# Reordering loads, stores, query products and tap groups in a two-layer diffusion backbone step

### What does this kernel compute?

```python
for i in range(DEPTH):
    sh1, sc1, g1, sh2, sc2, g2 = modulation(cond, ada_w[i], ada_b[i])   # silu(cond) @ w + b
    h = x * (1 + sc1) + sh1
    if i == 0:
        q, k, v = split(h @ w_qkv)             # 16 query heads, 4 key heads of 64
        # prompts: softmax over the 256 own keys and the sink; k, v are outputs too
        # samples: 2-D rotary on q and k; keys are a window of +-128 tokens, 256 context keys, the sink
        o = attention(q, k, v, sink) @ w_o
    else:
        a, gate = split(h @ pw1 + b)
        u = depthwise_conv31(a * sigmoid(gate)) + dw_b
        o = silu(layer_norm(u)) @ pw2 + b
    x = layer_norm(ALPHA * x + g1 * o)
    x = layer_norm(ALPHA * x + g2 * (square(relu((x * (1 + sc2) + sh2) @ w1 + b1)) @ w2 + b2))
```

### What was edited?

Five things change. (1) The loads of two modulation pieces are held until the last sample tile is prepared. (2) The stores of prompt keys and values are issued by ScalarE, not SyncE. (3) Section B begins with the key products of the sample tiles, and the halo products come after; prompt attention steps come every 0.7 main steps, not 1.05. (4) Of the 24 sample query products 12 (the halves m = 4 to 7) move to section C, between the value products and the first MLP products, where 8 empty steps were; they get rotary buffers of their own. In sample units the first attention-sum products come 3.5 to 2 steps behind the scores, not 2. (5) Two steps of other work are put ahead of the taps and after each group of them.

```diff
 def attn(s, first, per):
...
+    for k, (u, i) in enumerate(KEYS[s]):
+        behind = max(3.5 - 0.5 * i, 2) if s == 1 else 2
+        at = first + (k + behind) * per
+        plan.append((first + k * per, ("sc", s, k)))
+        plan.append((at, ("pv", s, k)))
...
         main.append(("sec", "T"))
+        other(2)
         for g in range(2):
-            for part in range(5):
+            for part in range(len(TAP_PARTS)):
                 main.append(("tap", s, o, g, part))
                 other(gap)
+            other(2)
         main.append(("sec", "D"))
...
-    main = [("rk", "halo", m) for m in range(2)] + [("v", 1, b) for b in (0, 1, 10, 11)]
-    main += [("rk", t, m) for t in range(3) for m in range(2)] + [("rq", t, m) for h in range(2) for t in range(3) for m in range(4 * h, 4 * h + 4)]
-    adas = [(2 + 4 * i, ("ada", 0, 2 + i // 2, i % 2)) for i in range(8)]
-    o += [("sec", "B")] + merge(main, attn(0, 1, 1.05), adas)
+    main = [("rk", t, m) for t in range(3) for m in range(2)]
+    main += [("rk", "halo", m) for m in range(2)] + [("v", 1, b) for b in (0, 1, 10, 11)]
+    main += [("rq", t, m) for t in range(3) for m in range(4)]
+    adas = [(4 + 2.5 * i, ("ada", 0, 2 + i // 2, i % 2)) for i in range(8)]
+    o += [("sec", "B")] + merge(main, attn(0, 1, 0.7), adas)
...
-    main = linear(0, "wo") + [("v", 1, b) for b in range(2, 10)] + b0[0][:8] + [("idle",)] * 8 + b0[0][8:] + b0[1] + b0[2]
+    main = linear(0, "wo")
+    late = [("rq", t, m) for t in range(3) for m in range(4, 8)]
+    main += [x for i in range(4) for x in (("v", 1, 2 + 2 * i), ("v", 1, 3 + 2 * i), late[i])]
+    main += [x for i in range(8) for x in (b0[0][i], late[4 + i])] + b0[0][8:] + b0[1] + b0[2]
...
-    plans += [attn(1, 24, 0.87), [(42, ("sec", "C2"))]]
+    plans += [attn(1, 28, 0.87), [(42, ("sec", "C2"))]]
...
+HOLD = {"ada0_2a": ("preph",), "ada0_2b": ("preph",)}
...
+        if p in HOLD:
+            n = max(n, steps.index(HOLD[p]))
...
-                    q.wait_ge(rope_set, ("rq", 2, 7))
+                    q.wait_ge(rope_set, ("rq", 2, 4 * jp + 3))
...
+                if step == ("v", 0, 7):
+                    q.wait_ge(k_copy, ("k", 0, 1, 1))
+                    act.dma_start(out=kPo, in_=KOUT).then_inc(*k_out.on("k", 16))
+                    q.wait_ge(v_copy, ("v", 0, 7))
+                    act.dma_start(out=vPo, in_=VOUT).then_inc(*v_out.on("v", 16))
...
+                if no == 0:
+                    q.wait_ge(prep_h, ("halo", 7))
...
+                if s == 1:
+
+                    q.wait_ge(rope_mm, ("rq", min((qcol + nqw - 1) // 352, 2), 7))
...
-        q.wait_ge(k_copy, ("k", 0, 1, 1))
-        sp.dma_start(out=kPo, in_=KOUT).then_inc(*k_out.on("k", 16))
-        q.wait_ge(v_copy, ("v", 0, 7))
-        sp.dma_start(out=vPo, in_=VOUT).then_inc(*v_out.on("v", 16))
```

More of the change, by code:

```diff
@@ L172, in attn @@
 def attn(s, first, per):
[L174 to L184, removed]
+    plan = []
+    for k, (u, i) in enumerate(KEYS[s]):
[3 more added lines that the diff above has]
+        plan.append((at, ("pv", s, k)))
+        if i == len(UNITS[s][u][2]) - 1:
+            plan.append((at, ("den", s, u)))
+            plan.append((at + 0.95 * per, ("ao", s, u)))
     return plan
@@ L406, in build_program @@
     DEN = view(X0 + 8192, [2, 512], F32)
-    RT = [[view(X0 + 12288 + i * 2048, [512], F32) for i in range(2)], [view(31232, [352], F32), view(X0 + 61440, [352], F32)]]
+    RT = [[view(X0 + 12288 + i * 2048, [512], F32) for i in range(2)], [view(31232, [352], F32), view(X0 + 61440, [352], F32)],
+          [view(X0 + 64000, [352], F32), view(X0 + 54336, [352], F32)]]
     HT = [view(X0 + 12288 + i * 2048, [512], F32) for i in range(3)]
@@ L462, in build_program @@
     ROPES = [x for x in STEPS if x[0] in ("rk", "rq")]
-    ROPE_BUF = {x: 0 if x[1] == "halo" else n % 2 for n, x in enumerate(ROPES)}
-    ROPE_PREV = {x: next((y for y in reversed(ROPES[:n]) if ROPE_BUF[y] == ROPE_BUF[x]), None) for n, x in enumerate(ROPES)}
+    ROPE_BUF = {x: 0 if x[1] == "halo" else n % 2 + (2 if x[0] == "rq" and x[2] >= 4 else 0) for n, x in enumerate(ROPES)}
+    ROPE_BUF = {x: {3: 1}.get(i, i) for x, i in ROPE_BUF.items()}
+    ROPE_PREV = {x: next((y for y in reversed(ROPES[:n]) if ROPE_BUF[y] == ROPE_BUF[x]), ("rk", "halo", 1) if ROPE_BUF[x] == 2 else None) for n, x in enumerate(ROPES)}
     made = {}
@@ L781, in act_program @@
                     else:
-                        q.wait_ge(rope_set, ROPES[-1])
+                        q.wait_ge(rope_set, ("rq", 2, 3))
                     act.activation(HT[no % 3][:, 0:tw], ps[:, b, 0:tw], AF.Relu, bias=vcol(f"b1_{l}", f * 8 + m)).then_inc(*relu_set.on(step))
```

### What did one profiled run look like?

One profiled execution on the slowest core, in us unless ns is written; L12 is line 12 of the kernel. 1 busy time (PEld: TensorE's weight loads), 2 busy tenths in 40 slices (PEclk: granted clock), 3 DMA queues, 4 the chain that ended last, 5 costly groups with the idle time before them and its releaser, 6 DMA issues.

```text
span 1692.6 us, 33167 instructions; the slowest of 8 cores (1678.6 to 1692.6 us)
## 1 busy us (share of the span) xinstructions
PE 1525.2 (90%) x12360; PEld 753.4 (45%) x12360; DVE 694.3 (41%) x1257; ACT 780.9 (46%) x1281; POOL 311.8 (18%) x479
## 2 busy tenths in 40 slices
PE   0869996898989999998979999999998999999995
PEld 0424342233324545645545456455444444444444
DVE  0227655343444666420242564431141645422216
ACT  0446545545451457224326274823343455842255
POOL 1017741000000434100101142400000133100001
PEclk9979997999999999999999999999999999999998
DMA  9966730225826337934143332425324253554402
GB/s 169 224 192 113 128 61 15 51 45 94 137 51 152 60 67 125 154 72 76 27 77 60 67 73 54 74 50 88 66 51 77 51 96 57 126 121 75 75 1 100
DMA packets 23738, 146.06 MB, mean 86 GB/s; under 512 B 2464, under 2 KB 5024, under 8 KB 8096
## 3 DMA queue, kind: packets, MB, share of 16 engines
q0 software_dynamic: 16560, 118.89, 39.7%
q1 hardware_dynamic: 7024, 25.07, 4.4%
HBM read 250.25 MB, written 10.49 MB: 154 GB/s over the span
## 4 chain that ended last, share of the span: by engine, by line
PE 77%; ACT 7%; issue 5%; DMA 5%; DVE 4%; POOL 0%; ACTq 0%; DVEq 0%; POOLq 0%; SPq 0%
PE ps L662 32%; PE ps L672 21%; PE ps L695 7%; PE ps L717 4%; DMA RING<-W 2%; PE ps L599 2%; DMA vP<-ARENA 2%; PE ps L618 2%; PE ps L685 2%; PE ps L683 2%; PE ps L643 2%; ACT ARENA L761 2%; ACT ps L785 1%; PE ps L645 1%; DVE ARENA L1053 1%
## 5 line engine op out<-in xcount | busy, mean ns | idle before, releaser
L662 PE MATMUL ps<-ARENA,RING 128*128 128x512 bf16 (+2 forms) x2368 | 472.7, 354 | 4.5 <-ACT ARENA L787 1.8
L662 PEld LDWEIGHTS ps<-ARENA,RING 128*128 128x128 bf16 x2368 | 228.9, 98 | 231.7 <-issue 22.3
L672 PE MATMUL ps<-HP,RING 128*128 128x512 bf16 x1024 | 241.6, 385 | 2.7 <-DVE ARENA L974 2.7
L672 PE MATMUL ps<-HS,RING 128*128 128x352 bf16 (+1 forms) x1280 | 235.9, 340 | 6.4 <-ACT ARENA L787 4.2
L785 ACT ACTIVATE ps<-ps,VEC 128x512 f32<-128x512 f32 (+1 forms) x224 | 134.6, 601 | 224.1 <-PE ps L672 222.3
L1065 POOL DMA_DIRECT2D RING<-W x111 | 60.6, 547 | 960.3 <-PE ps L662 368.7
L993 DVE SCALAR_TENSOR_TENSOR ARENA<-ps,COEF,ARENA 128x352 f32<-128x352 f32 (+2 forms) x208 | 129.0, 632 | 240.9 <-PE ps L662 240.7
L993 DVE SCALAR_TENSOR_TENSOR RP<-ps,COEF,RP 128x512 f32<-128x512 f32 x160 | 119.1, 749 | 170.0 <-PE ps L662 169.7
L672 PEld LDWEIGHTS ps<-HS,RING 128*128 128x128 bf16 x1280 | 123.1, 98 | 113.3 <-issue 14.0
L672 PEld LDWEIGHTS ps<-HP,RING 128*128 128x128 bf16 x1024 | 95.8, 99 | 126.7 <-issue 25.3
L761 ACT ACTIVATE ARENA<-ps 128x1024 bf16<-128x1024 f32 (+1 forms) x132 | 119.3, 904 | 67.2 <-PE ps L618 66.8
(11 more groups left out here) (106 smaller groups left out, 1652.8 us busy)
## 6 DMA issues: line engine op xcount, KB each, us to landing
RING<-W POOLq DMA_DIRECT2D x111, 1024.0 KB, 9.4
ARENA<-xT SPq DMA_DIRECT2D x3, 1408.0 KB, 26.9
ARENA<-xS SPq DMA_DIRECT2D x1, 4224.0 KB, 22.3
yP<-RP SPq DMA_DIRECT2D x8, 512.0 KB, 6.2
RP<-xP SPq DMA_DIRECT2D x1, 2048.0 KB, 18.1
RP<-xP POOLq DMA_DIRECT2D x1, 2048.0 KB, 49.2
ARENA<-xH SPq DMA_DIRECT2D x1, 2048.0 KB, 36.9
yS<-ARENA SPq DMA_DIRECT2D x4, 512.0 KB, 2.7
```

Source lines behind the costliest of these rows:

```text
L662: i = pe.matmul(ps[:, b, 0:tw], slot[:, kc, m % 4 * 128:(m % 4 + 1) * 128], src[:, kc, c0:c0 + tw], start=kc == 0, stop=kc == 7)
L672: i = pe.matmul(ps[:, b, 0:tw], slot[:, kc, m % 4 * 128:(m % 4 + 1) * 128], H[s][:, kc, a0:a0 + tw], start=kc == 0, stop=kc == 7)
```

### How long did it take before?

| what | value |
|---|---|
| median time | 1692.81 us |
| profiled execution, its own time | 1694.48 us |
| its span (slowest of 8 cores; 1678.6 to 1692.6) | 1692.6 us |
| TensorE matmul busy | 1525.2 us (90%) |
| ScalarE busy | 780.9 us (46%) |
| VectorE busy | 694.3 us (41%) |
| GpSimd busy | 311.8 us (18%) |
| chain that ended last, TensorE's share | 77% |
| mean granted TensorE clock of the eight cores | 0.970 to 0.976 |

### Did it help?

Change in run time: +2.0%.

The kernel after takes 1724.82 us (median of 4 runs, 1720.62 to 1729.9) against 1693.2 us before: ratio 1.0195, 95% interval 1.0175 to 1.0214. It is slower by about 32 us, where 34.5 us less had been forecast.

A forecast was written before the change was run, and what follows sets the result against it. TensorE, busy 90% of the span, was taken to bound the kernel. Of 51.5 us of loss, 20 were left and 3 added for taps: about 34.5 us won, so 1658 us, range 1640 to 1677.

The forecast's parts named there:

- 8 us for the denser first attention: First attention: 8 us left because 10 of 32 keys lose the product beside them and wait 0.8 us each for the exponential.
- 8 us for the second: Second attention: 8 us of the 51.5 us of loss left as not won.
- The sum of 51.5 us to be won: TensorE's idle time and low clock: 20.7 us from 80 to 120 us plus 30.8 us from 240 to 320 us.
- the moved queries: From 240 to 320 us: twelve moved query products fill idle steps of TensorE; no size of their own.
- The wait for the rotary table: 80 to 120 us: table waits for stores queued behind sample loads; own store queue helps win the 20.7 us lost there.
- 4 us for loads that are still late: Allowance of 4 us, taken off the 51.5 us of loss, for loads that still come late.
- The later first products of sample units: Sample units, 240 to 320 us: they cover the wait for the division of the unit before, 11.2 us in three waits.
- The tap groups: Taps: groups around them cover perhaps 3 of the 5.9 us that taps wait for VectorE to empty their banks.
- The rival that the prediction named: Held modulation pieces arrive late at every use, the stage stretches, exponentials chain; ends near 1700 us; slower given 0.04.

### Why was the prediction wrong?

The main cause of the slower kernel is the order of steps that share a position in the list. The rewritten plan put the attention divisions ahead of the exponentials of the scores at the same position. With this order alone put into the kernel before, it took 1737.24 us, ratio 1.026 (1.023 to 1.029), 44 us more. With this order alone taken out of the kernel after, it took 1684.12 us, ratio 0.9944 (0.992 to 0.9967), 41 us less than after.

The mechanism is a queue. ScalarE did its part of each step in the order of the list: scores ready at 163.71 us got their exponential at 165.93, because the two passes of a division stood ahead and waited 2.52 us for VectorE's denominator, which in turn stood behind rotary work. The scores have one pair of banks, so TensorE waited 2.82 us. ScalarE's wait ahead of the division grew from 36.2 to 65.5 us over the kernel, and TensorE's scores waited 66.1 us for exponentials, not 19.6. The Trainium skill, page "PSUM — Partial Sum Buffer", section "Engine vs sequencer instructions", says that the queues of ScalarE, VectorE and GpSimd are strict first-in, first-out; this trace agrees: the ready exponential did not pass the waiting division. Over the kernel, 31 of TensorE's 44 waits for exponentials, 56.4 of the 66.1 us, were for one directly behind a division; before, 4 of 25, 2.2 of 19.6 us. The new order also put scores behind sums in TensorE's own list; no run separates that from the order on ScalarE.

Point by point:

- **The step that failed: the new plan was taken for a change of lag and spacing only, and the order of its steps was put at nothing.** For waits in attention the prediction left "8 us for the denser first attention" (ten keys without a product beside them, 0.8 us each, a price read from the waits of the old order) and 8 us for the second. On the slowest cores the order cost 20.0 us in the first attention's section (114.66 us, with the scores first again 94.63) and 19.0 us from there to the reload of the sample that follows the last attention step (351.7 and 332.7 us). Of these 39.0 us, 24.6 were idle time of TensorE and 14.4 longer busy time at a lower clock. Thinning was not the main reason: with the twelve query products back in the first attention and the new order kept, the kernel took 1725.13 us, the same as after. The 8 us for thinning alone were nearer: with the scores first again, the scores of the first attention waited 11.3 us for exponentials, before 0.3.
- **The sum of 51.5 us to be won (idle time and low clock of TensorE from 80 to 120 and from 240 to 320 us) was wrong as well.** The idle time and the low clock were read correctly, but most of it was not won. Even with the old order of equal steps the whole change won only 9.5 us (ratio 0.9944), and from the end of the prompt queries to the sample reload its slowest core took 427.3 us, that of the kernel before 426.8. TensorE's idle time there was 67.4 us, before 57.5: its busy time fell from 369.3 to 360.0 us at a higher clock, and the gain was given back as waits, for ScalarE above all (scores waited 40.9 us for exponentials in the kernel, before 19.6). The other cores did a little better: over the eight, the median issue of the reload was at 514.1 us, before at 519.2. That the moved queries win 10 us or more is not seen (1688.62 and 1690.57 us without the move, 1682.89 to 1688.17 with it, the scores first in both); a few us stay open.
- **The wait for the rotary table: right cause, but other loads stood beside it.** The prediction let the table follow the stores at once and left 4 us for loads that are still late. With their own queue the stores landed in 15.6 and 20.0 us, not 34.3 and 35.2, and the table was issued at 89.03 us, not 105.09. But the two held weight pieces were issued at 86.63 us, and beside them the table took 17.2 us, where before no other load was issued in its 7.8 us. That the pieces slowed it is likely; no run holds them back alone. The table landed near 106.2 us, before near 112.9, but TensorE came to the wait earlier too and stood 10.6 us, before 7.2 and 3.2. The 4 us were too few.
- **The later first products of sample units, meant to cover the division: right, but no gain shown.** The wait for the division went from 11.2 to 0.6 us. With the scores first again and the old lag put back, that wait was 11.6 us, but the scores waited 12.1 us less for exponentials than with the new lag, and the times (ratios 0.9965 and 0.9944) can't be told apart.
- **The tap groups (two steps of other work around each group of taps): right mechanism, mis-sized.** The prediction gave them 3 us. All 13.4 us of waits of the taps for VectorE and ScalarE went away (5.9 + 4.5 + 3.0), and alone they won 6.9 us (0.9959, 0.9943 to 0.9976). They are the only part of the change with a gain shown by itself.
- **The rival that the prediction named** (weights that come late at every use) did not happen: TensorE's waits for weights in the kernel after were four, all within the first 93 us, 34.8 us; before, four of 36.8 us and one of 5.4. The stage did stretch and the exponentials did chain, but behind divisions.

What stays open: how the remaining 2.6 us (9.5 - 6.9) of the change with the scores first again divide among loads, stores, moved queries and lag; the intervals don't separate it from nothing.

### What carries over to other kernels?

When a list of steps is rebuilt, compare the order of each engine's queue, not only positions: where a sort keeps equal keys in order of entry, the order of entry is part of the schedule. A step that waits for another engine belongs behind whatever is ready on its queue. And idle time of the busiest engine need not be won by moving work into it: it may come back where the work left, as it did here.

### What did the runs show that was not expected?

A short wait can cost more than itself, because the clock may fall after it. After the wait of 2.82 us shown above, the eight products of 352 columns took 2.53 us in the kernel after, and the next eight 1.37 us:

```profile
167.63 2.53 PE L611 MATMUL ps<-HS,RING 128*128 128x352 bf16 x8
...
171.08 1.37 PE L611 MATMUL ps<-HS,RING 128*128 128x352 bf16 x8
```

Granted clock of the same core in the 4 us with the first of them and the 4 us after:

```profile
167.00:171.00 4.00, 3.92 (x16) 1.43 (x16) 0.67 (x3) 1.02 (x1) 0.00 (x0) 0.58 0.64 133
171.00:175.00 4.00, 2.59 (x36) 1.24 (x38) 2.47 (x6) 2.23 (x4) 2.96 (x4) 1.00 0.00 0
```

Most of the first stretch ran at the lower level (1.2 GHz), the second at full clock (2.4 GHz). Not every wait is followed by this; after another of 2.82 us the next eight products took 1.37 us:

```profile
117.58 0.39 PE L630 MATMUL ps<-ARENA 64*128 64x512 bf16 x2 [2.82 <-ACT ARENA L780]
...
118.46 1.37 PE L611 MATMUL ps<-HS,RING 128*128 128x352 bf16 x8
```

What decides it is not shown here. Over all, the busy time of TensorE grew with the waits: between the end of the prompt queries and the sample reload it was busy 374.4 us after and 360.0 us with the scores first again, for the same products; before it was 369.3 us.
